# Second layer's attention: half-height keys, scores of two heads on 64 rows each, heads handled in pairs

## The diff under test

The keys `kz` are stored once for every group in each partition half, without zeros, and their memset goes away. A score matmul takes 64 rows of queries and 64 rows of keys; the matmuls of two heads, on the upper and lower 64 rows and into two banks, are issued one behind the other. All loops go in steps of two heads: TensorE computes the scores of pair s, transposes pair s-2 and multiplies pair s-3 by the values; VectorE adds the biases of pair s, with one reciprocal and one gate product for both heads of pair s-1, and then scales that pair; ScalarE copies the transposes of pair s-2 and then takes the exponentials of pair s. There are six score buffers instead of five and four bias buffers instead of two. The early parts of the output projection come two at a time in steps 8 to 10.

```diff
+NSA_SCORE_BUFS = 6
...
-        kz_f = n.take(2 * G * 2 * S)
+        kz_f = n.take(G * 2 * S)
...
-        n_s = [n.take(6 * P) for _ in range(SCORE_BUFS)]
-        sc_f = n_s[3][:, 0:NT * H * CMP_PAD]
+        n_s = [n.take(6 * P) for _ in range(NSA_SCORE_BUFS)]
+        sc_f = n_s[4][:, 0:NT * H * CMP_PAD]
...
-        n_bias = [n.take(3 * P) for _ in range(2)]
+        n_bias = [n.take(3 * P) for _ in range(4)]
...
-        kz = kz_f.rearrange("p (x g b s) -> p x g b s", x=2, g=G, b=2)
+        kz = kz_f.rearrange("p (g b s) -> p g b s", g=G, b=2)
...
-                    ins = times(kz[64 * x:64 * x + 64, x, gx::2, b, :], src[64 * gx:64 * gx + 64, :, :], -1.0)
+                    ins = times(kz[64 * x:64 * x + 64, gx::2, b, :], src[64 * gx:64 * gx + 64, :, :], -1.0)
...
-            pool.memset(kz_f, 0.0).then_inc(nsa_zeroed, 1)
...
-                if h >= 2:
-                    drained(pool, f"far{h - 2}")
-                pool.tensor_scalar(n_bias[h % 2], dist, float(slopes[h]), None, ALU.mult).then_inc(bias_ready, 1)
+                if h >= 4:
+                    drained(pool, f"far{h - 4}")
+                pool.tensor_scalar(n_bias[h % 4], dist, float(slopes[h]), None, ALU.mult).then_inc(bias_ready, 1)
...
-            def nsa_scores(h):
-
-                i, x = divmod(h, 2)
-                for t, nm in enumerate((f"near{h}", f"far{h}")):
-                    may_fill(pe, nm)
+            def nsa_scores(i):
+
+                heads = (2 * i, 2 * i + 1)
+                for t, kind in enumerate(("near", "far")):
                     w = (t + 1) * P
-                    out = bk(nm)[:, 0:2 * w].rearrange("p (b s) -> p b s", b=2)
-                    fill(pe.matmul(out, nqT[:, i, t * P:(t + 1) * P], kz[:, x, h // HPG, :, 0:w], start=True, stop=True), nm)
+                    for h in heads:
+                        may_fill(pe, f"{kind}{h}")
+                    for x, h in enumerate(heads):
+                        out = bk(f"{kind}{h}")[:, 0:2 * w].rearrange("p (b s) -> p b s", b=2)
+                        rows = slice(HD * x, HD * (x + 1))
+                        fill(pe.matmul(out, nqT[rows, i, t * P:(t + 1) * P], kz[rows, h // HPG, :, 0:w], start=True, stop=True),
+                             f"{kind}{h}")
...
             nsa_scores(0)
-            nsa_scores(1)
             fill(selected_values(1), "vs")
...
-            for step in range(H + 5):
-                h = step
-                if 2 <= h < H:
-                    nsa_scores(h)
-                h = step - 4
-                if 0 <= h < H:
+            for step in range(H // 2 + 3):
+                if 1 <= step < H // 2:
+                    nsa_scores(step)
+                for h in (2 * step - 4, 2 * step - 3):
+                    if not 0 <= h < H:
+                        continue
                     pe.wait_ge(nprob_ready, h + 1)
...
-                if step >= 6 and step % 2 == 0:
-                    i = (step - 6) // 2
+                if step >= 3:
+                    i = step - 3
...
-                project("nsa", 0, 0, EARLY.get(step, ()))
+                if step >= H // 2:
+                    project("nsa", 0, 0, (2 * step - H, 2 * step - H + 1))
             rest_of_projection("nsa")
...
-            for step in range(H + 5):
-                h = step - 4
-                if 0 <= h < H:
+            for step in range(H // 2 + 2):
+                for h in (2 * step - 4, 2 * step - 3):
+                    if not 0 <= h < H:
+                        continue
...
-                h = step
-                if h < H:
-                    s = n_s[h % SCORE_BUFS]
-                    for t in range(NT):
-                        drained(act, (f"near{h}", f"far{h}")[t])
+                if step >= H // 2:
+                    continue
+                for t, kind in enumerate(("near", "far")):
+                    for h in (2 * step, 2 * step + 1):
+                        s = n_s[h % NSA_SCORE_BUFS]
+                        drained(act, f"{kind}{h}")
...
-            for step in range(H + 5):
-                h2 = step - 2
-                if 0 <= h2 < H:
-                    dve.wait_ge(nraw_prob, 4 * (h2 + 1))
-                    st(dve.reciprocal(v4d["rz"][:, h2], v4d["z"][:, h2]))
...
+            for step in range(H // 2 + 4):
+                done = slice(2 * step - 2, 2 * step)
+                if 1 <= step <= H // 2:
+                    dve.wait_ge(nraw_prob, 8 * step)
+                    st(dve.reciprocal(v4d["rz"][:, done], v4d["z"][:, done]))
+                if step < H // 2:
...
+                    for t, kind in enumerate(("near", "far")):
+                        for h in (2 * step, 2 * step + 1):
+                            nm = f"{kind}{h}"
+                            filled(dve, nm)
...
-                if h == 1:
+                if step == 0:
                     filled(dve, "vs")
...
-                if 0 <= h2 < H:
+                if 1 <= step <= H // 2:
                     st.wait()
-                    tt(v4d["cf"][:, h2], v4d["rz"][:, h2], gate4d[:, :, h2, 1:3], ALU.mult)
...
+                    tt(v4d["cf"][:, done].rearrange("p h t b -> p t h b"), v4d["rz"][:, done].rearrange("p h t b -> p t h b"),
+                       gate4d[:, :, done, 1:3], ALU.mult)
+                    for h in (2 * step - 2, 2 * step - 1):
...
```

More of the change, by code:

```diff
@@ L1355, in _ @@
             filled(act, "ks")
-            act.wait_ge(nsa_zeroed, 3)
             padded_keys(times, "ks", 0)
@@ L1720, in _ @@
             filled(dve, "cmp")
-            dve.wait_ge(nsa_zeroed, 3)
+            dve.wait_ge(nsa_zeroed, 2)
             drain(copy(cmp_f, bk("cmp")[:, 0:2 * G * CMP_PAD]), "cmp")
@@ L1755, in _ @@
             padded_keys(times, "kw", 1)
-            for step in range(H + 5):
-                h2 = step - 2
-                if 0 <= h2 < H:
-                    dve.wait_ge(nraw_prob, 4 * (h2 + 1))
-                    st(dve.reciprocal(v4d["rz"][:, h2], v4d["z"][:, h2]))
[L1761 to L1774, removed]
-                if h == 1:
+            for step in range(H // 2 + 4):
[5 more added lines that the diff above has]
+                    for h in (2 * step, 2 * step + 1):
+                        if h >= NSA_SCORE_BUFS:
+                            filled(dve, f"nprobT_b{h - NSA_SCORE_BUFS}")
+                        dve.wait_ge(bias_ready, h + 1)
+                    for t, kind in enumerate(("near", "far")):
+                        for h in (2 * step, 2 * step + 1):
+                            nm = f"{kind}{h}"
+                            filled(dve, nm)
+                            w = (t + 1) * P
+                            bias = n_bias[h % 4][:, t * P:t * P + w]
+                            for b in range(2):
+                                c0 = b * P if t == 0 else 2 * P + b * S
+                                ins = dve.tensor_tensor_reduce(n_s[h % NSA_SCORE_BUFS][:, c0:c0 + w], bk(nm)[:, b * w:(b + 1) * w], bias,
+                                                               1.0, HUGE, ALU.add, ALU.min, v4d["nm"][:, h, t, b:b + 1])
+                            drain(ins, nm)
+                if step == 0:
@@ L1779, in _ @@
                     drain(copy(pct_f, bk("pcT")[:, :]), "pcT")
-                if 0 <= h2 < H:
+                if 1 <= step <= H // 2:
                     st.wait()
-                    tt(v4d["cf"][:, h2], v4d["rz"][:, h2], gate4d[:, :, h2, 1:3], ALU.mult)
[L1783 to L1790, removed]
+                    tt(v4d["cf"][:, done].rearrange("p h t b -> p t h b"), v4d["rz"][:, done].rearrange("p h t b -> p t h b"),
+                       gate4d[:, :, done, 1:3], ALU.mult)
+                    for h in (2 * step - 2, 2 * step - 1):
+                        for t in range(NT):
+                            for b in range(2):
+                                c0 = b * P if t == 0 else 2 * P + b * S
+                                cols = slice(c0, c0 + (t + 1) * P)
+                                ins = times(n_s[h % NSA_SCORE_BUFS][:, cols], n_s[h % NSA_SCORE_BUFS][:, cols], v4d["cf"][:, h, t, b:b + 1])
+                        ins.then_inc(nprob_ready, 1)
+                if step >= 3 and step - 3 < H // 2:
+                    i = step - 3
                     filled(dve, f"nsa_o{i}")
```

## What the kernel has to compute

```python
def attend(args):
    ...
    sc = jnp.einsum('bqgjd,bngd->bgjqn', q_blk, k_cmp) * scale          # compressed keys
    ...
    o_c = jnp.einsum('bgjqn,bngd->bqgjd', p_c, v_cmp)
    ...
    sc = jnp.einsum('bqgjd,bqgnld->bgjqnl', q_blk, k_sel) * scale       # selected keys
    sc = jnp.where(dist_s >= 0, sc - slopes * dist_s, NEG_INF)
    p_s = jax.nn.softmax(...)
    o_s = jnp.einsum('bgjqnl,bgqnld->bqgjd', p_s, v_sel)
    ...
    sc = jnp.einsum('bqgjd,bkgd->bgjqk', q_blk, k_w) * scale            # window of keys
    sc = jnp.where(vis_w, sc - slopes * dist_w, NEG_INF)
    p_w = jax.nn.softmax(sc, axis=-1)
    o_w = jnp.einsum('bgjqk,bkgd->bqgjd', p_w, v_w)
    o = g_blk[..., 0:1] * o_c + g_blk[..., 1:2] * o_s + g_blk[..., 2:3] * o_w
return o.reshape(b, s, h * d) @ w_o
```

## Baseline

| what | value |
|---|---|
| median of 3 runs (lowest to highest) | 867.17 us (866.47 to 867.46) |
| span of the profiled execution | 865.6 us |
| busy over the span: TensorE, VectorE, ScalarE, GpSimd | 96%, 26%, 17%, 4% |
| second layer's attention loop, from the first score matmul to the rest of the output projection | 491.3 to 551.05 us |
| 513 to 518 us, busy of 5.00 us: TensorE, VectorE, ScalarE, GpSimd | 5.00, 4.93, 4.24, 1.76 |
| 503 to 508 us, the same | 3.66, 4.96, 4.69, 2.28 |
| 538 to 543 us, the same | 5.00, 3.86, 2.57, 0.00 |
| granted TensorE clock in these three stretches | 1.00 |

### Its profile

The page is one execution under the profiler, slowest core; times in us unless marked ns, Lnnn a source line. Parts: engine busy times, 40 slices in busy tenths (PEclk is TensorE's granted clock), DMA queues, the critical chain, the costliest instruction groups (busy, mean ns, idle before and its releaser), DMA issues.

```text
span 865.6 us, 9530 instructions
## 1 busy us (share of the span) xinstructions
PE 826.9 (96%) x3662; PEld 462.8 (53%) x3662; DVE 226.3 (26%) x763; ACT 148.6 (17%) x385; POOL 37.3 (4%) x46
## 2 busy tenths in 40 slices
PE   7999988999999999997999999988999999999995
PEld 4457445544544535534988856545544545535532
DVE  0258343011111111114011499243111111111104
ACT  0238100100100100101001288100100100100100
POOL 0100000000000000001300132000000000000000
PEclk9999988999999999998999999998999999999999
DMA  9980474899598588989632430474899598588971
GB/s 338 414 359 2 194 285 154 338 377 378 217 376 351 242 353 355 425 336 383 250 105 91 158 134 2 183 286 155 347 366 378 227 366 357 245 344 357 426 280 49
DMA packets 28320, 237.68 MB, mean 275 GB/s; under 512 B 2448, under 2 KB 4800, under 8 KB 14080
## 3 DMA queue, kind: packets, MB, share of 16 engines
q1 hardware_dynamic: 27072, 232.86, 67.4%
q0 software_dynamic: 1216, 4.38, 1.3%
HBM read 236.18 MB, written 1.05 MB: 274 GB/s over the span
## 4 chain that ended last, share of the span: by engine, by line
PE 90%; DVE 7%; issue 2%; ACT 1%; DMA 0%; DVEq 0%; SPq 0%; ACTq 0%
PE bank L856 39%; PE bank L839 14%; PE bank L927 7%; PE bank L790 6%; PE bank L1076 5%; PE bank L1016 3%; PE bank L984 2%; PE bank L1096 2%; DVE work L1394 2%; DVE work L1772 2%; PE bank L1115 1%; PE bank L900 1%; PE bank L1127 1%; PE bank L1163 1%; PE bank L774 1%
## 5 line engine op out<-in xcount | busy, mean ns | idle before, releaser
L856 PE MATMUL bank<-work 128*64 128x512 f32 x768 | 226.3, 595 | 1.1 <-DVE work L1580 1.1
L856 PE MATMUL bank<-weight_slots,work 128*64 128x512 f32 x768 | 223.2, 594 | 0.0
L839 PEld LDWEIGHTS bank<-work,x_tok 128*128 128x128 f32 x512 | 124.5, 334 | 13.4 <-issue 12.4
L856 PEld LDWEIGHTS bank<-weight_slots,work 128*64 128x64 f32 x768 | 70.5, 137 | 109.7 <-issue 109.6
L839 PE MATMUL bank<-work,x_tok 128*128 128x128 f32 x512 | 127.9, 405 | 0.0
L856 PEld LDWEIGHTS bank<-work 128*64 128x64 f32 x768 | 69.8, 137 | 106.0 <-issue 104.4
L1234 ACT ACTIVATE work<-bank 128x256 f32<-128x256 f32 (+3 forms) x114 | 54.6, 498 | 309.4 <-PE bank L839 140.3
L927 PE MATMUL bank<-work 128*128 128x512 f32 x128 | 59.2, 605 | 0.0
L790 PE MATMUL bank<-weight_slots,work 128*128 128x512 f32 x128 | 57.2, 597 | 0.0
L1264 ACT ACT_TABLE_LOAD x14 | 18.0, 1283 | 183.5 <-PE bank L856 183.5
L1076 PE MATMUL bank<-xT,weight_slots 128*128 128x256 f32 x192 | 43.7, 390 | 0.0
(11 more groups left out here) (159 smaller groups left out, 643.5 us busy)
## 6 DMA issues: line engine op xcount, KB each, us to landing
work<-in_moe_w SPq DMA_DIRECT2D x44, 2048.0 KB, 12.8
weight_slots<-in_moe_w SPq DMA_DIRECT2D x40, 2048.0 KB, 14.5
weight_slots<-in_moe_w SPq DMA_DIRECT2D x16, 1024.0 KB, 16.7
work<-in_moe_w SPq DMA_DIRECT2D x8, 1024.0 KB, 8.8
weight_slots<-in_nsa_w_in SPq DMA_DIRECT2D x4, 2048.0 KB, 20.3
weight_slots<-in_mla_w_o SPq DMA_DIRECT2D x2, 2048.0 KB, 32.0
weight_slots<-in_nsa_w_o SPq DMA_DIRECT2D x2, 2048.0 KB, 7.8
weight_slots<-in_mla_w_kvb SPq DMA_DIRECT2D x1, 2048.0 KB, 20.3
```

Source lines behind the costliest of these rows:

```text
L839: ins = pe.matmul(bk(nm)[:, c * P:(c + 1) * P], x_tok[:, t, 4 * half + c::KD], pick[:, t, :], start=(t == 0), stop=(t == NT - 1))
L856: ins = pe.matmul(out[CAP * x:CAP * (x + 1), :], src[:, k, CAP * x:CAP * (x + 1)], ws[x][:, k, cols], start=(k == 0), stop=(k == chunks - 1))
```

## On the chip

New time over old: 1.0029, so close to no change.

The changed kernel took 868.82 us (median of 5, 867.41 to 870.32) beside 866.47 us for the kernel before (865.49 to 867.46): ratio 1.0029, 95% interval 1.0016 to 1.0042. It is slower, by about 2.4 us (1.4 to 3.6 us by the interval). Measured again beside more runs of both it took 869.6 us against 867.76 us, ratio 1.0022 (1.0013 to 1.0032).

A forecast was written before the change was run, and what follows sets the result against it. VectorE was taken to set the pace; scores about 2.3 us earlier for the last pair, against ScalarE's late exponentials and 0.5 us idle at the end, left 0 to 1 us gained: 866.6 us, range 864.0 to 869.4.

The forecast's parts named there:

- Two heads' scores for the price of one: TensorE's score matmuls: two heads on separate 64-row halves cost one head's time, some 1.3 us less per pair.
- The saved 10 us of TensorE turns into idle time, at no cost: TensorE: nearly all of the 10 us saved on scores becomes idle, as VectorE's adds, scalings and copies stay unchanged.
- VectorE sets the pace at about 5.8 us a pair: Attention loop: VectorE sets the pace, 5.99 us for two heads before, about 0.17 us less per pair.
- The strongest way to slower: ScalarE's pair cycle grows past VectorE's, 0.4 us more for each of seven pairs, 870.0 us; slower overall 0.20.
- The loop begins about 1.2 us sooner: Ahead of the loop: VectorE's 2.68 us wait for the value projection shrinks by about 1.2 us.
- the 1.0 us for fewer small instructions: VectorE: one reciprocal and one small product per pair go away, about 0.17 us each time, 1.0 us over six pairs.
- The end gives all of it back: Loop end: 3.5 us of exponentials ahead of copies delay a transpose from 537.11 to about 537.7 us; then 0.5 us idle.

## Review

### Why the time rose while the forecast had it level or a little lower

The main cause: handled in pairs, TensorE waits for ScalarE in the attention loop (busy 7.46 us of the ten from 528 us on, 9.18 before the change), and the chip then grants it 1.2 GHz for part of the loop. With TensorE kept busy in those gaps by added matmuls, and nothing else altered, the kernel took 867.11 us, where the changed kernel took 869.6 us and the kernel before 867.76 us in runs beside them. Filling the gaps gives back 2.5 us, and what is left beside the kernel before is within the spread of the runs (ratio 0.9996, 0.9986 to 1.0007). In two profiles of the changed kernel the stretch from the value projection to the transposes behind the output projection took 87.71 us, each with one spell of 1.2 GHz in a different place; with the gaps filled it took 86.08 us at full clock, and its transposes in the loop started when they did without the added work; before the change it took 85.63 us. Of the 2.08 us lost there, 1.63 us is the clock and 0.45 us the schedule. The Trainium skill, page "TensorE: Matmul & The Clock Gate", section "What's actually happening", says that "the default state is throttled, and activity releases the throttle". By that rule the trace agrees: the granted clock is 0.83 over 508 to 518 us behind ten us with 6.19 us of work, and 1.00 where added matmuls make that 8.78 us. The busy time of ten us does not tell it alone: in the second profile of the changed kernel 6.90 us of work from 498 to 508 us were followed by a clock of 1.00, and the low stretch came behind 7.21 us of work from 528 to 538 us.

Point by point:

- *Two heads' scores for the price of one.* Right. A pair's scores took 1.56 us (8 records), as a single head's did before. With the keys padded again and pairs kept, a pair took 2.85 us (2.78 us as a piece of the chain of waits). The Trainium skill, page "TensorE: Matmul & The Clock Gate", section "Why this matters for your kernels", says that small-K matmuls at different row groups run concurrently; the trace agrees for two groups of 64 rows in float32.
- *The saved 10 us of TensorE turns into idle time, at no cost.* This is the step that failed. Idle it became (busy 50.42 us of the sixty from 490 us on, 57.84 before), but the forecast gave idle time no price: its sum has no term for the clock, and names none as a way to slower. The price was 1.6 us for the spell of low clock that each changed profile has in the loop (87.71 against 86.08). A further price in the router and gather work behind the loop is not shown: that part took 24.74 and 25.07 us in the changed profiles, 24.83 before the change, and 23.77 with the gaps filled.
- *VectorE sets the pace at about 5.8 us a pair.* Wrong in who; the size came out near, 5.72 us, though by other terms. VectorE needs at most about 5.5 us (5.72 less a wait of 0.24), because the eight scalings of a pair took 2.46 us where the forecast had twice 1.55. ScalarE's run of copies and exponentials, with its wait of 0.60 us for a transpose between two copies, sets 5.72 us, and VectorE waits for it 0.19 to 0.79 us in an undisturbed pair. The strongest way to slower was forecast as this cycle growing 0.4 us past VectorE's for each of seven pairs, 870.0 us in all. The cycle did take the lead, but stayed 0.27 us under the old 5.99, so that the time came out near 870.0 does not bear out that way.
- *The loop begins about 1.2 us sooner.* Nearly: from the start of the value projection to VectorE's copy of the values took 8.79 us instead of 9.68, so 0.9 us; the wait ahead of that copy shrank by 0.6 us, from 2.68 to 2.06. With the 1.0 us for fewer small instructions the forecast's own terms add up to 2.2 us, where it says 2.3.
- *The end gives all of it back.* Right in direction, and it gives back more than was gained. The transpose behind ScalarE's last run of exponentials was forecast 0.6 us later than before; counted from the value projection it came 0.3 us later where no spell of low clock lay ahead of it (49.57 us against 49.27). TensorE waited 1.69 us for ScalarE before the transpose at 538.25 us and 0.62 us in the next step, since the exponentials of the last pair come in one run ahead of the copies. With the clock at full speed throughout, the stretch was 0.45 us longer than before (86.08 against 85.63), where 0 to 1 us of gain was forecast.

What the two halves of the change do apart: pairs with padded keys took 874.81 us, 7.1 us over the kernel before, because transposes, the copy between them, values and scores then form one chain of 6.79 us a pair where a pair of heads took 5.99 us before. Half-height keys take 5.2 us of that back (869.6 us). Half-height keys without pairs took 866.41 us, ratio 0.9990 with an interval of 0.9978 to 1.0002, so the loss comes with the pairs and not with the half-height keys. Where the low clock falls in an execution differs from run to run, and a single profile can hide it: in the first profile of the changed kernel the span was only 1.2 us longer, as a spell that the kernel before had at 480 to 485 us was missing ahead of the loop. The medians and the mean clock over the runs (0.9745 changed, 0.979 before and with the gaps filled) show what one trace does not. The mean clock does not say all either: two runs of the changed kernel with 0.979 still took 869.2 us, where runs of the kernel before with 0.978 took 867.9 us on average. Which part of that gap is the 0.45 us of the schedule, and which is where in the execution the low clock falls, is open. Not settled is why half-height keys by single heads, whose TensorE also idles, kept the clock of the kernel before.

### What to carry to other kernels

Taking work off an engine that is no longer the bottleneck can cost time when that engine is TensorE (here it did in pairs of heads, and not with half-height keys alone): ask how much of each stretch it stays busy and whether its granted clock holds, and compare mean clocks over several runs. Before grouping work in pairs, write down the closed chain through a bank that has one buffer (transpose, copy, transpose): its length per pair, and not the sum of any engine's work, can set the pace. A cheap test for a clock loss is to fill the gaps with matmuls that nothing reads: if the time falls while the engine's other work starts where it did before, it was the clock.

### What the runs showed of the hardware that was not expected

The scalings of VectorE are slower while GpSimd works on the bias. In the changed kernel eight take 2.46 us at 523.19 us, with GpSimd's two bias products in flight, and 1.93 us at 528.90 and 534.61 us, where GpSimd is idle; before the change four took 1.54 or 1.55 us beside a bias product and, behind the last one, 1.01 us. No run took GpSimd's work away and left the rest, so that GpSimd is the cause is read from this pattern alone. GpSimd's timeline in the changed kernel, and a group of scalings behind the last bias in the kernel before:

```profile
522.47 2.52 POOL L752 TENSOR_SCALAR work<-const 128x384 f32<-128x384 f32 x2 [4.77 <-DVE nsa_small L1779]
```

```profile
538.01 1.01 DVE L1394 TENSOR_SCALAR work<-work,nsa_small 128x128 f32<-128x128 f32 x4
```

The delay is about 0.54 us for each group of scalings beside GpSimd's work, once a head before and once a pair after; that is most of the 0.64 us a pair by which the scalings came out shorter than forecast (2.46 against twice 1.55). The Trainium skill, page "SBUF — State Buffer", section "Summary: rules for kernel authors", says that where VectorE is in a 2-port perf mode, or has two inputs in SBUF while GpSimd reads SBUF, the second of the two to issue fully blocks until the first finishes. The trace shows less than that: before the change the delay is 0.54 us beside a GpSimd instruction of 1.17 us that started 0.03 us ahead of the scalings (520.56 and 520.59 us).
